# A two-block transformer on one core: row norms applied late, tiles turned inside the weight jobs, and the second attention reordered with half of its output projection inside

## The diff under test

- The first attention's output is split on the way out of PSUM (`outputs_hi`, `take_outputs`) into `O_`, in other memory than `Ah` and `Al`; the first W_o job waits for heads 0 to 11 at its start and for the last four before its seventh half.
- In the norms before W1 and before w_in, rows are turned unscaled, a tile of 512 columns at a time (`turn_tile`, `take_tile`), in the middle of the next job (`before(hq)`); the last tile before the third half of the job that needs it. The row factor of the norm before W1 comes in as its square `rsq1` where W2's result is added (`add_scaled_tile`); that of the final norm (`rfin`) where W_out's result is added (`add_to_scaled_tile`), and that of the mixer's norm times it (`rmix`) where w_in's results leave PSUM. W2 waits for each hidden tile by itself.
- Loops over jobs are written out.
- The second attention goes in steps. Units are ordered by group and query block, 4 heads each. The logits' bias, smallest of the negated row and sum are one VectorE instruction for each branch; the weights are turned without division, and the division and the gate come on the product of four heads (`group_out`). The compressed branch is made at the start (`compressed_out`). Step s does the logits of unit s, the turn of s-2, the values of s-3; each second step has a quarter of a W_out job (`wout_part`), over the pooling half of W_out's rows. The other half of the rows follows behind the steps. The first four halves of W_out are converted ahead of the steps.

The core of the diff (first VectorE and ScalarE, then TensorE, last ScalarE in the attention):

```diff
+            def add_scaled_tile(end, a_index, n, scale):
+
+                dve.wait_ge(parts_used, end)
+                cols = slice(n * 512, n * 512 + 512)
+                for m in range(MT):
+                    V_.scalar_tensor_tensor(xr[:, m, cols], banks[2 * (a_index % 2) + m][:, :], scale[:, m:m + 1],
+                                            xr[:, m, cols], ALU.mult, ALU.add).then_inc(acc_evac[a_index % 2], 1)
...
+            for half, (j1, j2, a1, a2) in enumerate(((J_W1, J_W2, A_W1, A_W2), (J_W1B, J_W2B, A_W1B, A_W2B))):
+                for n in range(8):
+                    second(j1 + n, between=(lambda: take_tile("norm1", 1, H_NORM1, 3)) if half + n == 0 else None, at=5)
+                    first(j1 + n + 1)
+                    wait_acc_evac(dve, a1 + n)
+                    h = tmp[:, n % 2 * 1024:n % 2 * 1024 + 1024]
+                    V_.tensor_tensor(h, h, h, ALU.mult).then_inc(h_squared, 1)
+                    if half + n == 0:
+                        dve.wait_ge(sq_done, 16)
+                        link(V_.tensor_reduce(rsq1[:, :], v3(ss, 0, MT, NT), AX_X, ALU.add))
+                        link(V_.tensor_scalar(rsq1[:, :], rsq1[:, :], 1.0 / D, EPS, ALU.mult, ALU.add))
+                        link(V_.reciprocal(rsq1[:, :], rsq1[:, :]))
+                    dve.wait_ge(h_hi, 8 * half + n + 1)
+                    cols = slice(n * 1024, n * 1024 + 1024)
+                    V_.tensor_tensor(hTl[:, cols], h, hThf[:, cols], ALU.subtract).then_inc(h_ready, 1)
+                for n in range(NT):
+                    for kq in range(2):
+                        second(j2 + 2 * n + kq)
+                        if half and n and kq == 0:
+                            take_tile("norm2", 2, H_NORM2, n - 1)
+                        first(j2 + 2 * n + kq + 1)
+                    add_scaled_tile(used(j2 + 2 * n + 1), a2 + n, n, rsq1)
+                    if half:
+                        if n == 0:
+                            dve.wait_ge(gbc_landed, 16)
+                        dve.wait_ge(sq_done, 16 + 4 * n + 2)
+                        cols = slice(n * 512, n * 512 + 512)
+                        for m in range(MT):
+                            V_.tensor_tensor(xr[:, m, cols], xr[:, m, cols], gbc[:, cols], ALU.mult).then_inc(x2_ready, 1)
+
+
+            def final_and_mix_norms():
+
+                dve.wait_ge(sq_done, 30)
+                link(V_.tensor_reduce(ms[:, :], v3(ss, 0, MT, NT), AX_X, ALU.add))
+                V_.tensor_scalar(ms[:, :], ms[:, :], 1.0 / D, EPS, ALU.mult, ALU.add).then_inc(ms_ready, 1)
+                dve.wait_ge(rt_ready, 2)
+                link(V_.reciprocal(rfin[:, :], rt[:, :]))
+                dve.wait_ge(sq_done, 32)
+                link(V_.tensor_reduce(ms[:, :], v3(ss_y, 0, MT, NT), AX_X, ALU.add))
+                link(V_.tensor_tensor(ms[:, :], ms[:, :], rfin[:, :], ALU.mult))
+                link(V_.tensor_tensor(ms[:, :], ms[:, :], rfin[:, :], ALU.mult))
+                V_.tensor_scalar(ms[:, :], ms[:, :], 1.0 / D, EPS, ALU.mult, ALU.add).then_inc(ms_ready, 1)
+                dve.wait_ge(rt_ready, 3)
+                link(V_.reciprocal(rmix[:, :], rt[:, :]))
+                V_.tensor_tensor(rmix[:, :], rmix[:, :], rfin[:, :], ALU.mult).then_inc(rmix_ready, 1)
...
             last.then_inc(pc_ready, 1)
+            for w in range(4):
+                conv(J_WOUT, w)
...
             def logits(u):
-                h, q = u // 2, u % 2
+                g, q, r, gq = att_unit(u)
                 w = P * (q + 1)
-                k = att_use(u, 0)
-                dve.wait_ge(aux_done, k + 1)
-                if u >= 2:
-                    dve.wait_ge(e_ready, 2 * (u - 1))
-                (V_.tensor_tensor(sA[q][:, :, 0:w], aux(k)[:, :].rearrange(
-                    "p (b s) -> p b s", b=2)[:, :, 0:w], TB[:, h, S - w:S].unsqueeze(1).broadcast_to((P, 2, w)), ALU.add)
-                 ).then_inc(aux_evac[k % 4], 1)
-                wait_aux_evac(dve, k)
-                link(V_.tensor_reduce(nrm[:, 4 * q:4 * q + 2], sA[q][:, :, 0:w], AX_X, ALU.max))
-                V_.tensor_scalar(nrm[:, 4 * q:4 * q + 2], nrm[:, 4 * q:4 * q + 2], -1.0, None, ALU.mult
-                                 ).then_inc(s_ready, 1)
...
+                dve.wait_ge(lg_done, u + 1)
+                if u >= 4:
+                    dve.wait_ge(turned, turn_use(u - 4) + 1)
+                for b in range(2):
+                    last = V_.tensor_tensor_reduce(
+                        out=sA[u % 4][:, b, 0:w], in0=banks[6 + u % 2][:, b * S:b * S + w], in1=TB[:, 4 * g + r, S - w:S],
+                        scale=-1.0, scalar=3e38, op0=ALU.add, op1=ALU.min,
+                        accum_out=nrm[:, 2 * (u % 4) + b:2 * (u % 4) + b + 1])
+                last.then_inc(s_ready, 1)
+
+            def group_out(gq):
+
+                g, q = gq // 2, gq % 2
+                c = nrm[:, 24 + 8 * (gq % 2):32 + 8 * (gq % 2)]
+                dve.wait_ge(e_ready, 8 * (gq + 1))
+                link(V_.reciprocal(c, nrm[:, 8 + 8 * (gq % 2):16 + 8 * (gq % 2)]))
+                g0 = q * WIN_REST + 12 * g
+                gate = gates[:, g0:g0 + 12].rearrange("p (r t) -> p t r", t=3)[:, 1:3, :]
+                c2 = c.rearrange("p (b r) -> p b r", b=2)
+                link(V_.tensor_tensor(c2, c2, gate, ALU.mult))
+                dve.wait_ge(pv_done, 4 * gq + 4)
+                link(V_.tensor_tensor(ot, banks[2 + gq % 2][:, :].rearrange("p (n d) -> p n d", n=8),
+                                      c.unsqueeze(2).broadcast_to((P, 8, DK)), ALU.mult))
+                cols = ob[:, q, 256 * g:256 * g + 256]
+                for b in range(2):
+                    last = V_.tensor_tensor(cols, cols, ot[:, 4 * b:4 * b + 4, :].rearrange("p r d -> p (r d)"), ALU.add)
+                    if b == 0:
+                        link(last)
+                last.then_inc(o_added, 1)
...
+            for s in range(40):
+                if s and s % 8 == 0 and s <= 32:
+                    n = s // 8 - 1
+                    add_to_scaled_tile(used(J_WOUT - 1) + 4 * (n + 1), A_WOUT + 2 * n, n, rfin)
+                if s < 32:
+                    logits(s)
...
+                if s >= 7 and (s - 7) % 4 == 0 and s < 36:
+                    group_out((s - 7) // 4)
+                if s >= 14 and (s - 14) % 8 == 0:
+                    out_lo((s - 14) // 8)
+                if s >= 3 and s % 2 and s < 35:
+                    wout_conv(4 + (s - 3) // 2)
...
+                add_tile(used(J_WOUT - 1) + 16 + 4 * (n + 1), A_WOUT + 8 + n, n)
...
+            def turn_tile(name, n):
+
+                for u in range(2 * n, 2 * n + 2):
+                    k = X[name] + u
+                    wait_aux_free(pe, k)
+                    turn(k, [((2 * c + m) * P, xr[:, m, (2 * u + c) * P:(2 * u + c + 1) * P])
+                             for c in range(2) for m in range(MT)])
...
-            pe.wait_ge(a_lo, 4)
-            with pe.Fori(0, 2) as i:
-                for n in range(2):
-                    rows_job(J_WO + n, A_WO + n, jd=i * 2, am=i * 2)
-            turn_stream(X["norm1"], 1)
+            for n in range(NT):
+                def before(hq):
+                    if n == 0 and hq == 0:
+                        wait_aux_evac(pe, X["sb"] + 35)
+                    if n == 0 and hq == 6:
+                        wait_aux_evac(pe, X["sb"] + 47)
+                    if n and hq == 4:
+                        wait_acc_evac(pe, A_WO + n - 1)
+                        turn_tile("norm1", n - 1)
+                rows_job(J_WO + n, A_WO + n, x=O_, before=before)
...
+                for n in range(8):
+                    def before(hq):
+                        if half + n == 0:
+                            if hq == 2:
+                                wait_acc_evac(pe, A_WO + 3)
+                                turn_tile("norm1", 3)
+                            wait_aux_evac(pe, X["norm1"] + hq)
+                    cols_job(j1 + n, a1 + n, before=before)
+                for n in range(NT):
+                    for kq in range(2):
+                        def before(hq):
+                            if n == 0:
+                                pe.wait_ge(h_ready, 2 + 8 * half + (16 * kq + 2 * hq) // 4 + 1)
+                            if half and n and kq == 0 and hq == 4:
+                                pe.wait_ge(x2_ready, 2 * n)
+                                turn_tile("norm2", n - 1)
+                        rows_job(j2 + 2 * n + kq, a2 + n, x=H_, k0=16 * kq, first=kq == 0, last=kq == 1, before=before)
...
+            def compressed_out():
+
+                for q in range(MT):
+                    for n in range(2):
+                        for h in range(8):
+                            g, r = 2 * n + h // R, h % R
+                            mm = nc.tensor.matmul(banks[2 * q + n][:, h * DK:(h + 1) * DK], PcT[:, R * q + r, :],
```

(81 more changed lines are left out.)

506 lines of the change are left out of this document (257 added, 249 removed).

## The kernel as it stood

| | us |
|---|---|
| time, median of 3 runs | 3450.86 (3449.48 to 3454.14) |
| the profiled execution's own time | 3449.76 |
| its span, first to last instruction | 3447.9 |
| TensorE matmuls busy | 2853.1 |
| VectorE busy | 1703.9 |
| ScalarE busy | 842.2 |
| GpSimd busy | 702.3 |
| mean granted TensorE clock, of 2.4 GHz | 0.898 |

### One profiled run, no edit

How to read it: one execution, slowest core, us unless ns; L and a number is a source line. 1 busy time by engine, 2 the same in 40 slices (tenths; PEclk the granted TensorE clock), 3 DMA queues, 4 the chain that set the end, 5 groups by cost and what they waited for, 6 DMA issues and landing times.

```text
span 3447.9 us, 34056 instructions
## 1 busy us (share of the span) xinstructions
PE 2853.1 (83%) x12688; PEld 2040.4 (59%) x12688; DVE 1703.9 (49%) x2469; ACT 842.2 (24%) x1210; POOL 702.3 (20%) x647
## 2 busy tenths in 40 slices
PE   5999889999999979876698617777878787787779
PEld 5888679988997867764478603333333333333347
DVE  3444445544554444523345784554554545545544
ACT  3444444433443444212234200000000000000023
POOL 0000000000000000000000025555555555555510
PEclk9999999999999989875599859989998989899989
DMA  5444345555555536410044159999999999999963
GB/s 177 158 145 158 130 154 181 184 174 191 185 183 173 192 126 220 113 49 0 25 157 144 42 209 419 422 422 422 422 422 422 400 422 422 422 422 422 422 263 122
DMA packets 234641, 839.21 MB, mean 243 GB/s; under 512 B 21691, under 2 KB 29195, under 8 KB 168252
## 3 DMA queue, kind: packets, MB, share of 16 engines
q0 software_dynamic: 73728, 536.90, 37.5%
q1 hardware_dynamic: 154188, 298.44, 26.0%
q10 hardware_dynamic: 6640, 2.70, 0.3%
HBM read 835.86 MB, written 2.13 MB: 243 GB/s over the span
## 4 chain that ended last, share of the span: by engine, by line
PE 62%; DMA 12%; DVE 11%; issue 7%; POOL 5%; ACT 2%; ACTq 1%; POOLq 0%; DVEq 0%
DMA big<-in_peer_u,idxc 12%; PE bank L1527 11%; PE bank L1232 8%; PE bank L1235 8%; PE bank L1234 8%; PE bank L1252 6%; PE bank L1256 6%; PE bank L1254 6%; DVE big L1164 2%; POOL big L1582 2%; POOL idxc L1573 2%; PE bank L1460 1%; PE bank L1481 1%; PE bank L1263 1%; POOL vrows L1589 1%
## 5 line engine op out<-in xcount | busy, mean ns | idle before, releaser
L1527 PE MATMUL bank<-vrows,eacc 128*128 128x512 f32 x2048 | 1007.3, 653 | 355.8 <-DVE eacc L1177 355.6
L754 DVE TENSOR_TENSOR wl<-raw,wh 128x1024 fp32r<-128x1024 f32 (+1 forms) x544 | 654.4, 1210 | 826.5 <-ACT wh L466 826.4
L1527 PEld LDWEIGHTS bank<-vrows,eacc 128*128 128x128 f32 x2048 | 421.0, 210 | 942.1 <-issue 678.6
L1164 DVE CUSTOM_DVE_ANT_0 big<-big,tmp 128x2048 f32<-128x2048 f32 x256 | 576.4, 2290 | 586.2 <-DMA big<-in_peer_u,idxc 585.9
L466 ACT CAST wh<-raw 128x1024 fp32r<-128x1024 f32 (+1 forms) x544 | 561.7, 1038 | 884.2 <-PE bank L1235 515.5
L1252 PE MATMUL bank<-Ah,wh 128*128 128x256 f32 x1792 | 509.3, 284 | 7.3 <-DVE Al L744 7.3
L1256 PE MATMUL bank<-Ah,wl 128*128 128x256 f32 x1792 | 508.5, 284 | 0.0
L1254 PE MATMUL bank<-Al,wh 128*128 128x256 f32 x1792 | 508.4, 284 | 0.0
L1252 PEld LDWEIGHTS bank<-Ah,wh 128*128 128x128 f32 x1792 | 345.5, 193 | 8.2 <-issue 8.2
L1254 PEld LDWEIGHTS bank<-Al,wh 128*128 128x128 f32 x1792 | 345.5, 193 | 0.0
L1256 PEld LDWEIGHTS bank<-Ah,wl 128*128 128x128 f32 x1792 | 345.4, 193 | 0.0
(11 more groups left out here) (205 smaller groups left out, 2143.8 us busy)
## 6 DMA issues: line engine op xcount, KB each, us to landing
raw<-in_mlp_w SPq DMA_DIRECT2D x128, 1024.0 KB, 5.1
raw<-in_sb_w_qkv SPq DMA_DIRECT2D x48, 1024.0 KB, 5.1
raw<-in_w_in SPq DMA_DIRECT2D x28, 1024.0 KB, 4.9
raw<-in_sb_w_o SPq DMA_DIRECT2D x16, 1024.0 KB, 5.0
raw<-in_w_out SPq DMA_DIRECT2D x16, 1024.0 KB, 5.0
raw<-in_peer_w_q SPq DMA_DIRECT2D x16, 1024.0 KB, 5.0
raw<-in_ple_w_gate SPq DMA_DIRECT2D x16, 1024.0 KB, 5.0
big<-in_peer_u,idxc POOLq DMA_INDIRECT x256, 13.3
```

Of the source, the lines that this page charges most:

```text
L754: V_.tensor_tensor(wlv[hq % 4][:, :, 0:width], raw_half[hq][:, :, 0:width], whf[hq % 4][:, :, 0:width], ALU.subtract).then_inc(split_done, 1)
L1164: V_.tensor_tensor_reduce(out=ubuf[g][b], in0=ubuf[g][b], in1=xn[:, m, :], scale=1.0, scalar=0.0, op0=ALU.mult, op1=ALU.add, accum_out=hcu ...
L1527: mm = nc.tensor.matmul(banks[4 * m + n][:, :], diag[g][b], vbuf[g][b][:, n * 512:n * 512 + 512], start=False, stop=last and g == GROUPS - ...
```

## Expected

Weight jobs were taken as bound by TensorE, the second attention by a chain with one unit in flight. Gains of 61.9 before the attention and 103.7 in it make 165.6: 3449.76 - 165.6 = 3284 us, range 3256 to 3345.

## Timing with the edit

The edit saved 5.3% of the run time.

The changed kernel takes 3266.42 us (median of 4 runs, 3261.71 to 3272.50) against 3450.17 beside it (4 runs, 3446.18 to 3454.14): a ratio of 0.9467, interval 0.9450 to 0.9484. Between the profiled executions the gain is 3449.76 - 3261.71 = 188.0 us (the one after is the fastest of its four; between the medians it is 183.8); 165.6 were predicted. The forecast of 3284 is 18 us too high, inside the range, and the direction was right.

What follows compares the result with a forecast made beforehand.

Steps and rivals of the forecast that it cites:

- The four parts up to the attention: Output split 8.1 us, W1 to W2 passages 16.9, first norm 13.5, final and second norms 23.4: gain 61.9, bounds 50 and 66.
- the one wait: First w_in job: TensorE waits 1.1 us for the last tile, whose chain takes 6.5 us against 5.4.
- B: Norms' waits return at seven seams, VectorE or ScalarE 5 us later at each: 35 us lost, 3319; chance 0.08 shared with D.
- D: Tiles turned inside jobs are still waited for in full: norms' 36.9 us come back, 3321; chance 0.08 shared with B.
- TensorE's work at 2.4 GHz: Second attention and W_out: 70.8 us of present work, 2.4 for 16 transposes, 87.0 for W_out, together 160.2.
- changes between kinds: Second attention: TensorE's switches between kinds of matmul, 21 us in all before, half taken: 10; bounds 0 and 21.
- late start: Second attention: VectorE's four conversions stand ahead of copies TensorE needs, 4 x 1.21 = 4.8 us.
- cold start: Second attention starts at 1.2 GHz: dearer compressed-branch products and W_out's first half, 8.2 us.
- tail: End of the second attention: the last group's sum on VectorE stops TensorE 1.7 us; with clock 2.7.
- waits left over: Second attention: VectorE's four adds ahead of a unit's logits, 0.7 us each, and short clock falls: 7; bounds 0 and 100.
- Rival A: The second attention stays at 1.2 GHz and gains nothing: 3390 us, or 3337 if half cold; chance 0.07 full, 0.12 half.
- C: Slower: TensorE waits for each attention step's own chain at 1.2 GHz, 10.5 us a step, kernel 3478; chance 0.03.

Runs made afterwards that it cites:

- experiment 1: Changed kernel, but W2 again waits for all hidden tiles of a half before its first product; 3281.50 us, ratio 0.9508 to the kernel before.
- experiment 4: Changed kernel with late scaling kept, but both norms' four tiles turned at the seam, not inside weight jobs; 3282.87 us, ratio 0.9507 to the kernel before.
- experiment 7: Changed kernel, but VectorE does the second attention's fused add-and-minimum twice per unit; 3279.97 us, ratio 0.9501 to the kernel before.
- Experiment 2: Changed kernel, but the 16 W_out parts stand behind the second attention's last step, not inside the steps; 3318.81 us, ratio 0.9614 to the kernel before.

## Review

### Why the prediction was right, and what it mis-sized

**The four parts up to the attention.** Predicted 61.9, measured 65.9 (the transposes of the compressed probabilities start at 1465.4 instead of 1531.3). The split gave 8.5 (8.1), the passages 17.0 (16.9); experiment 1 loses 14 of these again. The norms gave 14.9 (13.5) and 25.1 (23.4); the one wait is 1.04 (1.1). The norms' term was mis-sized in one factor: eight transposes were priced 1.2 us from 16 in 2.40 us "with their waits", and take 0.79 without waits, 1.6 us less for each norm. Rivals B and D are refuted by PE's rows above, with 913.97 of 915.00 us busy over all seams; experiment 4 puts the turns at the seam, and 14 us of the 36.9 that D priced come back.

**The attention.** Predicted 192.9, measured 178.7. By the prediction's terms, from the windows above (cold is at 1.2 GHz):

| term | predicted | measured |
|---|---|---|
| TensorE's work at 2.4 GHz | 160.2 | 161.2 (172.4 busy, less 11.2 that the low clock cost) |
| changes between kinds | 10 | none beside the work |
| late start | 4.8 | 1.7 |
| cold start | 8.2 | 9.4 |
| tail | 2.7 | 4.9 (3.1, and 1.8 cold) |
| waits left over | 7 | 1.5 |

What the low clock cost is half of 13.66 and of 2.17, 0.30 of 4.90 (these 9.4 are the cold start) and 0.04 of 45.60 (1.8, in the tail). The terms that failed are "changes between kinds of matmul" and "waits left over", 15.5 us too high together; the others make 1.3 the other way, and 14.2 is the difference. The first was read off the wrong engine. The row is PEld's, the weight loader's; the rows for PE itself, in the same stage of the kernel before, are these:

```profile
PEld bank L1263 <- DVE tmp L1035: 87.2, 31, 3.2
PE bank L1263 <- DVE tmp L1035: 71.5, 31, 2.4
...
PEld bank L1478 <- issue: 9.9, 31, 0.3
PEld bank L1460 <- issue: 9.9, 30, 0.3
```

PE's busy 136.10 us and its 71.5 us of waits make 207.6 of the 209.58: only 2.0 us were left for all changes, though the loader had two rows of 9.9. In the kernel after the loader still waits, and the timeline at 1529.97 shows 0.35 us of it while PE ends its last product. What a change costs inside PE's busy time had been counted already, in the first term. The second term had counted 0.7 us for each add of VectorE ahead of a unit's logits; experiment 7 shows some 9 us of slack there, enough to hide them. The pace was forecast well: 4.90 + 107.52 us for 32 units are 3.5 us each, against 3.6.

Three slips in the prediction's sums change nothing that matters: eight products in 1.1 us are 0.14 each and not 0.12, the items of its cold start add up to 8.5, and those of its "28 us in all" to 29.3.

Rival A, the attention at 1.2 GHz, was the right one to fear: no row that the prediction cites shows wide and narrow products mixed, so that the parts would bring the clock up was a judgement, and it came true. Experiment 2 comes nearest to A, by moving the parts. The stage without wide products stays at 1.2 GHz with TensorE busy all the time, so the clock did not follow from being busy. Nor did it follow from narrow products alone: in the kernel before, 256 products of 64 rows and 128 columns, behind 32 full-row ones of 256 columns (so not half-row products alone, as the prediction reads it), held 2.4 GHz to the end of 35.61 us. What sets the two stages apart was not tried. A's price, 3390 - 3284 = 106 us, was for parts that run in cold steps too, where they take 43.5 us more, and held 11 us more for changes than the forecast; with the parts at 2.4 GHz behind, and changes that cost nothing, it is 51. C was refuted by the rows of PE in the steps.

The transposes did not keep the clock down, as the prediction weighed under the rule that they do not count as activity (the Trainium skill, TensorE: Matmul & The Clock Gate, Part 4: PE-mode transpose): the steps ran at 2.4 GHz with 96 of them inside. With the parts between them this does not test the rule itself; the row at 493.80 does, where the clock rose while TensorE ran nothing but transposes.

The expert stage "must keep its 1497 us": 1493.8. That is 3.6 less, within what the same kernel shows from run to run (1612.05 and 1618.32 from the end of W_out on), so no part of the gain is claimed there.

### What to carry to other kernels

Where a stage of narrow products runs at half the clock, try wide products of another stage between them: here 16 parts cost nothing, because the other instructions took some 64 us instead of 110, and without them the steps stayed at 1.2 GHz. How many are needed, and how they should be spread, was not settled: twelve, spread otherwise and with longer stops of TensorE, held the clock only in part. For idle of TensorE read the rows of PE and not those of its weight loader, and add busy time and waits up to the length of the stage before pricing anything else.
